# Prompt attention by pairs of heads: two heads' products issued in turn, in one loop

### What is the reference?

```python
# B = 1, S = 1024, H = 8, Dh = 64; branches (window, dilation): (128, 1), (512, 4), (2048, 16)
def attention_prompt(q, k, v):
    parts = [dilated_branch_prompt(q, k, v, d, w // d) for (w, d) in ATT_BRANCHES]
    out = combine_branches(parts).astype(q.dtype)
    ...
# inside a branch, over the keys it can see:
    s = jnp.where(valid, q . k, -jnp.inf)
    m = jnp.max(s, axis=-1)
    p = jnp.exp(s - m[..., None])
    l = jnp.sum(p, axis=-1)
    acc = p . v
# combine: weights exp(m - max m) over the branches; sum(w * acc) / sum(w * l)
```

### What does the change do?

Blocks of the two heads of a pair become one step t of a single loop over all 32 tiles (4 pairs, 8 query tiles). TensorE issues the score products, the value products and the products with ones of the two heads in turn; transposes stay one head after the other. Probabilities, transposed probabilities and the small per-row values have four buffers in place of two. Scores of step t + 1 wait until the scores of both heads of step t are read; values of both heads raise one semaphore together. The waits no longer need the starting counts and the outer loop.

```diff
-        probs = at(word, 2, SEQ); word += 2 * SEQ
-        turned = at(word, 2, SEQ); word += 2 * SEQ
+        probs = at(word, 4, SEQ); word += 4 * SEQ
+        turned = at(word, 4, SEQ); word += 4 * SEQ
...
         @block.tensor
         def _(pe):
...
+            def scores(t):
+
+                pair, i = divmod(t, TT)
+                if t >= 1:
+                    pe.wait_ge(scores_read, 2 * t)
+                for s in range(0, width[2 * t], 512):
+                    e = min(width[2 * t], s + 512)
+                    for half in range(2):
+                        r = slice(64 * half, 64 * half + 64)
+                        last = pe.matmul(psum[:, 2 * half + s // 512, 0:e - s], feat_q[r, pair, i * P:(i + 1) * P],
+                                         feat_k[r, pair, s:e], start=True, stop=True)
+                        if e == width[2 * t]:
+                            last.then_inc(scores_ready, 1)
+
+            def turn(n):
+                pe.wait_ge(exp_ready, n + 1)
+                for b in range(pieces[n]):
+                    piece = before[n] + b
+                    if piece >= 2:
+                        pe.wait_ge(piece_copied, piece - 1)
+                    for k in range(4 * b, min(width[n] // P, 4 * b + 4)):
+                        last = pe.transpose(psum[:, 4 + piece % 2, (k % 4) * P:(k % 4 + 1) * P],
+                                            probs[:, n % 4, k * P:(k + 1) * P], m["ident"])
+                    last.then_inc(piece_ready, 1)
+
+            def values(t):
+                pair, i = divmod(t, TT)
+                pe.wait_ge(piece_copied, before[2 * t + 2])
+                if t >= 2:
+                    pe.wait_ge(out_copied, t - 1)
+                for k in range(i + 1):
+                    for half in range(2):
+                        pe.matmul(psum[64 * half:64 * half + 64, 6 + t % 2, 0:P],
+                                  at(V0 + k * 512 + pair * P + 64 * half, 64),
+                                  turned[:, 2 * (t % 2) + half, k * P:(k + 1) * P], start=k == 0, stop=k == i)
+                pe.wait_ge(share_ready, 2 * t + 2)
+                for half in range(2):
+                    last = pe.matmul(psum[64 * half:64 * half + 64, 6 + t % 2, P:2 * P], m["ones"][:, 0:64],
+                                     shares[:, 2 * (t % 2) + half, :], start=True, stop=True)
+                last.then_inc(values_ready, 1)
+
+            scores(0)
+            for t in range(TILES):
+                if t + 1 < TILES:
+                    scores(t + 1)
+                turn(2 * t)
+                turn(2 * t + 1)
+                if t >= 1:
+                    values(t - 1)
+            values(TILES - 1)
...
         @block.vector
...
+            for t in range(TILES):
+                add_bias(2 * t)
+                add_bias(2 * t + 1)
+                if t >= 1:
+                    share(2 * t - 2)
+                    share(2 * t - 1)
+                if t >= 2:
+                    scale_out(t - 2)
...
         @block.scalar
...
+            for t in range(TILES):
+                exps(2 * t)
+                exps(2 * t + 1)
+                copy_pieces(2 * t)
+                copy_pieces(2 * t + 1)
```

More of the change, by code:

```diff
@@ L418, in attend_prompt @@
         bias = m["bias"]
-        probs = at(word, 2, SEQ); word += 2 * SEQ
-        turned = at(word, 2, SEQ); word += 2 * SEQ
+        probs = at(word, 4, SEQ); word += 4 * SEQ
+        turned = at(word, 4, SEQ); word += 4 * SEQ
         feat_q, feat_k = m["feat"][:, FQ], m["feat"][:, FK]
-        shares = at(word, 2, P); word += 2 * P
+        shares = at(word, 4, P); word += 4 * P
         spread = at(word, 2, P); word += 2 * P
[L424 to L427, removed]
+        top = at(word, 4, 1); word += 4
+        neg_top = at(word, 4, 1); word += 4
+        total = at(word, 4, 1); word += 4
+        inv = at(word, 4, 1); word += 4
         assert word <= BIAS0
@@ L438, in attend_prompt @@
         block = c.enter_context(nc.Block())
[L440 to L444, removed]
+        TILES = H // 2 * TT
+        BLOCKS = 2 * TILES
+        width = [(n // 2 % TT + 1) * P for n in range(BLOCKS)]
+        pieces = [1 if w <= 512 else 2 for w in width]
         before = [sum(pieces[:n]) for n in range(BLOCKS + 1)]
-        PIECES = before[-1]
-        SPARE = 4
         @block.sync
@@ L456, in _ @@
         def _(pe):
[L457 to L503, removed]
@@ L505, in _ @@
+            scores(0)
[7 more added lines that the diff above has]
+            values(TILES - 1)
         @block.vector
         def _(dve):
-            dve.sem_inc(scores_read, 2)
-            dve.wait_ge(bias_loaded, 16)
[L510 to L548, removed]
@@ new lines, in add_bias @@
+            def add_bias(n):
+                w = width[n]
+                dve.wait_ge(scores_ready, n + 1)
+                if n >= 4:
+                    dve.wait_ge(piece_copied, before[n - 3])
+                scores = psum[:, 2 * (n % 2):2 * (n % 2) + 2, :].rearrange("p a b -> p (a b)")
+                dve.tensor_tensor_reduce(probs[:, n % 4, 0:w], scores[:, 0:w],
+                                         bias[:, SEQ - w:SEQ], 1.0, LOWEST, ALU.add, ALU.max,
+                                         top[:, n % 4, :]).then_inc(scores_read, 1)
+                dve.drain()
+                dve.tensor_scalar(neg_top[:, n % 4, :], top[:, n % 4, :], -1.0, None, ALU.mult).then_inc(max_ready, 1)
@@ new lines, in share, with scale_out @@
+            def share(n):
+                dve.wait_ge(exp_ready, n + 1)
+                if n >= 4:
+                    dve.wait_ge(values_ready, n // 2 - 1)
+                dve.reciprocal(inv[:, n % 4, :], total[:, n % 4, :])
+                dve.drain()
+                dve.tensor_scalar(shares[:, n % 4, :], m["ident"], inv[:, n % 4, :], None,
+                                  ALU.mult).then_inc(share_ready, 1)
+            def scale_out(t):
+                pair, i = divmod(t, TT)
+                dve.wait_ge(values_ready, t + 1)
+                dve.tensor_copy(spread[:, t % 2, :], psum[:, 6 + t % 2, P:2 * P])
+                dve.drain()
+                dve.tensor_tensor(at(XT0 + i * P + pair * T, P), psum[:, 6 + t % 2, 0:P],
+                                  spread[:, t % 2, :], ALU.mult).then_inc(out_copied, 1)
@@ L550, in _ @@
+            dve.wait_ge(bias_loaded, 16)
+            for t in range(TILES):
[6 more added lines that the diff above has]
+                    scale_out(t - 2)
+            share(BLOCKS - 2)
+            share(BLOCKS - 1)
+            scale_out(TILES - 2)
+            scale_out(TILES - 1)
         @block.scalar
         def _(act):
-            act.sem_inc(piece_copied, SPARE)
@@ L554, in _ @@
[L554 to L577, removed]
@@ new lines, in exps, with copy_pieces @@
+            def exps(n):
+                act.wait_ge(max_ready, n + 1)
+                act.activation(probs[:, n % 4, 0:width[n]], probs[:, n % 4, 0:width[n]], ACT.Exp,
+                               bias=neg_top[:, n % 4, :], accum_out=total[:, n % 4, :]).then_inc(exp_ready, 1)
+            def copy_pieces(n):
+                if n >= 4:
+                    act.wait_ge(values_ready, n // 2 - 1)
+                for b in range(pieces[n]):
+                    s, e = 512 * b, min(width[n], 512 * b + 512)
+                    act.wait_ge(piece_ready, before[n] + b + 1)
+                    act.copy(turned[:, n % 4, s:e],
+                             psum[:, 4 + (before[n] + b) % 2, 0:e - s]).then_inc(piece_copied, 1)
```

### What did one profiled run look like?

How to read it: one execution, slowest core, us unless ns; L and a number is a source line. 1 busy time by engine, 2 the same in 40 slices (tenths; PEclk the granted TensorE clock), 3 DMA queues, 4 the chain that set the end, 5 groups by cost and what they waited for, 6 DMA issues and landing times. The chain is left out here.

```text
span 3634.0 us, 54589 instructions
## 1 busy us (share of the span) xinstructions
PE 3381.6 (93%) x20435; PEld 2046.0 (56%) x20435; DVE 2581.0 (71%) x5334; ACT 1309.6 (36%) x2581; POOL 1028.2 (28%) x1074
## 2 busy tenths in 40 slices
PE   7999998869899988799999999997899999999997
PEld 4668664246546654465655555554455555555554
DVE  4222443145442369999999999996888888888887
ACT  3000343132120012367767677663222222222222
POOL 0000000000000000488999989993111111111110
PEclk9999889977799999999999999999999999999998
DMA  3220933542342235478887788879877887788874
GB/s 140 93 98 24 344 120 147 194 163 93 108 161 74 74 125 190 147 249 279 285 291 263 275 279 283 289 257 377 345 289 285 298 299 294 285 298 297 295 283 155
DMA packets 213104, 803.41 MB, mean 221 GB/s; under 512 B 33824, under 2 KB 92320, under 8 KB 169088
## 3 DMA queue, kind: packets, MB, share of 16 engines
q1 hardware_dynamic: 176000, 531.81, 40.5%
q0 software_dynamic: 36864, 268.45, 21.0%
HBM read 665.19 MB, written 201.98 MB: 239 GB/s over the span
## 5 line engine op out<-in xcount | busy, mean ns | idle before, releaser
L1670 PE MATMUL psum<-arena 128*128 128x400 f16 x6144 | 1095.8, 336 | 53.8 <-DVE arena L1718 53.4
L2027 PE MATMUL psum<-arena 128*128 128x400 f16 x6144 | 1049.6, 332 | 27.9 <-DVE arena L2073 27.9
L1670 PEld LDWEIGHTS psum<-arena 128*128 128x128 f16 x6144 | 597.0, 99 | 481.0 <-DVE arena L1718 62.6
L2027 PEld LDWEIGHTS psum<-arena 128*128 128x128 f16 x6144 | 596.5, 97 | 481.0 <-DVE arena L2073 28.3
L1642 POOL TENSOR_SCALAR arena<-arena 128x128 f16<-128x128 f16 x800 | 712.2, 904 | 54.1 <-DVEq L1848 26.3
L116 POOL DMA_INDIRECT arena<-in_experts,arena x256 | 304.1, 1188 | 1176.1 <-DVE arena L149 1079.3
L135 ACT ACTIVATE arena<-arena 128x1 f32<-128x1 f32 x256 | 51.6, 202 | 932.8 <-DVE arena L128 932.7
L149 DVE SCALAR_TENSOR_TENSOR arena<-arena 128x1024 f32<-128x1024 f32 x256 | 331.8, 1296 | 18.6 <-issue 2.8
L2080 DVE TENSOR_TENSOR arena<-arena,psum 128x800 f32<-128x800 f32 x256 | 252.0, 984 | 108.2 <-PE psum L2027 108.2
L128 DVE CUSTOM_DVE_ANT_0 arena<-arena 128x1024 f32<-128x1024 f32 x256 | 311.3, 1219 | 16.2 <-DMA arena<-in_experts,arena 15.3
L1899 ACT ACTIVATE arena<-arena 128x128 f16<-128x128 f16 x800 | 245.1, 388 | 88.9 <-DVE arena L1856 88.7
(11 more groups left out here) (230 smaller groups left out, 3741.1 us busy)
## 6 DMA issues: line engine op xcount, KB each, us to landing
arena<-in_u_feat SPq DMA_DIRECT2D x128, 512.0 KB, 6.7
arena<-in_experts SPq DMA_DIRECT2D x128, 512.0 KB, 5.3
scratch_acts<-arena SPq DMA_DIRECT2D x128, 400.0 KB, 4.1
arena<-scratch_gates SPq DMA_DIRECT2D x32, 1600.0 KB, 7.7
arena<-scratch_acts SPq DMA_DIRECT2D x128, 400.0 KB, 6.7
scratch_gates<-arena SPq DMA_DIRECT2D x48, 1024.0 KB, 6.8
out_k_win_sample<-in_cache_k SPq DMA_DIRECT2D x32, 1022.0 KB, 21.7
out_v_win_sample<-in_cache_v SPq DMA_DIRECT2D x32, 1022.0 KB, 21.2
```

Source lines behind the costliest of these rows:

```text
L1670: last = pe.matmul(psum[:, 2 * p + k, 0:SLD], w[:, s, q, :], xs[:, q, k * SLD:(k + 1) * SLD], start=q == 0 and w is u_hi and xs is x_hi, s ...
L2027: last = pe.matmul(psum[:, 2 * (n % BANKS) + i, 0:SLD], w[:, s, k, q * P:(q + 1) * P], hs[:, s, k, i * SLD:(i + 1) * SLD], start=k == 0 an ...
```

### How long did it take before?

| | |
|---|---|
| time, median of 3 runs (lowest to highest) | 3620.8 us (3616.18 to 3634.34) |
| span of the profiled execution, which is its own time | 3634.0 us |
| TensorE busy, whole span | 3381.6 us (93%) |
| VectorE, ScalarE busy, whole span | 2581.0 us (71%), 1309.6 us (36%) |
| prompt attention: first score product starts | 364.93 us |
| prompt attention: last product with ones starts | 593.81 us |
| from 340 to 589 us: TensorE, VectorE, ScalarE busy | 242.43, 105.28, 90.75 us of 249.00 |
| the same stretch: granted TensorE clock | 0.89 |
| score products (L465), TensorE busy by width 512, 384, 256, 128 | 57.8, 16.7, 11.7, 6.5 us |
| value products (L487), products with ones (L493) | 82.9, 27.6 us |
| transposes (L477) | 49.8 us |

### What did the forecast say?

TensorE was taken to bound prompt attention (some 229 us); halving scores, values and sums saves about 100 us, leaving some 150 us of TensorE. With waits the stage takes about 162 us, 67 less: 3553 us, range 3532 to 3592.

### What happened to the run time?

The kernel now needs 2.4% less time.

The changed kernel takes 3544.65 us (median of 4 runs, 3540.08 to 3549.43), the kernel before 3627.57 us (median of 4 runs, 3616.18 to 3638.27): a ratio of 0.9763, 95% interval 0.9733 to 0.9793. That is some 83 us or 2.4% less, and inside the range forecast. The executions of the kernel before fall into two groups, up to 3624 us and from 3628 us on, so its median moves by some 10 us from one set of runs to the next.

A forecast was written before the change was run, and what follows sets the result against it.

The forecast's parts named there:

- TensorE sets the time of the stage: Prompt attention, some 229 us: TensorE idles little, VectorE and ScalarE are busy under half; what the stage gains goes to the end.
- Halves by columns overlap: Values and sums, 64 columns per head: products of the two heads overlap fully, read from starts 0.05 to 0.06 us apart.
- Halves by rows overlap too: Score products, 64 rows of the array per head: assumed to overlap fully as well, with no row showing it.
- The sum: TensorE in prompt attention: scores 92.7 us, values and sums 110.5 us; at half, about 100 us saved.
- What is left: Prompt attention after the change: some 150 us of TensorE, transposes (49.8 us) staying; the stage expected at about 162 us.
- The clock may fall more often: Prompt attention: the granted clock, 0.89 in this stage, may fall more often when TensorE waits; no separate size given.
- VectorE limits the narrow tiles: Prompt attention per tile: VectorE's chain takes 3 to 4 us in narrow tiles, 5 in the widest against TensorE's some 6.
- the way to a slower kernel: Prompt attention: paired halves do not overlap and waiting scores expose VectorE's chain; then about 3640 us; chance of slower 0.04.

### Why was the prediction right?

The cause of the gain is that TensorE works on the two heads of a pair at the same time, each in its own half of the array. With the order of issue, the loop and the buffers of the changed kernel kept and both heads put into the same half, the kernel took 3610.36 us in place of 3544.65: 65.7 of the 83 us are this overlap. The rest goes mostly with the clock, as far as the profiles tell. The mechanism forecast is the one that acted; that the time came within 9 us of the forecast is in part luck, since two terms were sized wrong and the clock's share went the other way.

- **TensorE sets the time of the stage, and a shorter stage is a shorter kernel.** Right. The stage fell from 229 to 138 us in the profiled executions, and what follows it took 3040 us before and 3036 us after.

- **Halves by columns overlap.** This was read from a place where two heads met in the kernel before, 0.05 to 0.06 us between starts (the end of the loop's first pass is a second one); right. The 576 value products took 38.7 us of TensorE in two halves and 70.2 us in one half, with 7 us of the stage at half clock in both. With the columns alone put into one half the kernel took 3578.01 us, 33.4 us more. The Trainium skill, "TensorEngine Tiling (Array Packing)", section Tiling Modes, says that different tiles of the array can load weights and multiply in parallel, and its overview gives up to 2 times for a dimension of at most 64; the trace agrees, with 70.2 / 38.7 = 1.8 here.

- **Halves by rows overlap too.** This was assumed without a row. It held: the widest step's eight score records took 1.99 us in two halves and 3.70 us in one, and with the rows alone put into one half the kernel took 3575.96 us, 31.3 us more, of which some 5 us are, by estimate, a longer stretch at half clock in that kernel (17 us against 7).

- **The sum: half of 92.7 us of scores and of 110.5 us of values and ones, some 100 us of TensorE.** This term was mis-sized. Those durations held some 54 us at half clock. With 7 us at half clock and without overlap scores take 73.8 us and values with ones 89.9 us; with overlap 43.3 and 51.4, somewhat more than half. So the overlap removed 69 us of TensorE's busy time, not 100, and 65.7 us of the kernel's time.

- **What is left: 150 us of TensorE and 12 us in which it waits, 162 us for the stage.** The first was too high. It added up busy times of groups, and the end of one group overlaps the start of the next: before, the groups add up to 253 us in a stage of 229. Now they add up to 137 us in a stage of 138 in which TensorE stood still for some 15 (9.6 us before transposes, 5.1 before scores). Halving the scores, values and ones and taking 100 us from the 229 would have left 129, not 150, so this error and the one above worked against each other. The waits were sized about right.

- **The clock may fall more often.** Wrong in direction, and it helped to make up for the saving that was put too high. In the profiled executions the stage had the clock at half (1.2 GHz) for about 54 us before and 7 us after; TensorE got through 29 products in 10 us at a granted clock of 0.50 and 54 at 0.94, so 47 us less at half clock are, by estimate, some 23 us of time. The profiled execution before is one of the long ones, so against its median this is less. It is no effect of the overlap: with both heads in the same half it was 7 us as well, and that kernel was still 0.58% (0.38 to 0.77%) faster than the kernel before. One pass over all pairs, block after block, took 3621.54 us, a ratio of 0.9989 (0.9976 to 1.0002), and had the clock at half for 31 us, all at the start of the stage. Against it the steps of two heads without overlap show 24 us less at half clock, 12 us of time, and a stage that is 15 us shorter (201 against 216 us). The other kernels with steps of two heads had 10 to 17 us at half clock, so the 7 us are no fixed value; why such steps get the full clock back earlier was not tried. The seam between the two passes bears on some executions only: of the kernel before, 10 of 17 took up to 3624 us, like the kernel without the seam, and 7 took 3628 us and more, at a lower mean clock. The kernel with both heads in the same half was faster than the short ones too, by some 9 us (3610.36 against 3619.6 us, the median of the short ones timed beside it).

- **VectorE limits the narrow tiles at 3 to 4 us a step, TensorE the widest at 6.** The widest was right, 5.96 us. The narrow ones were limited by VectorE, as said, but some are shorter: from one step's scores to the next it took 2.4 us at width 384 and 3.6 us at 512, and both times the next scores waited for VectorE's reduction (0.28 and 0.89 us). The prediction named no wait for ScalarE: in the wide steps the second head's transposes waited for its copies, 16 times and 9.3 us in the stage.

- **That the next scores wait for both heads' reads would expose VectorE.** This was the way to a slower kernel, and it cost little: the scores waited for the reductions 8 times in the stage, 4.5 us together.

A finding bears on where such a gain may be had without a change of order. With the halves kept but, within a step, all score and all value products of one head issued before those of the other, the kernel took 3565.03 us, and only 20.4 us of the overlap were lost. The scores overlapped in full, with four records of one head before four of the other; the values overlapped in part (58.0 us, against 38.7 in turn and 70.2 in one half), with up to 16 records of one head before those of the other. No record of the ones started ahead of more than three value records that precede it in the program. In the kernel before, whole groups of transposes and of other products stood between those of the two heads; that this kept them from overlapping is likely, but no run tried it. The Trainium skill, "TensorE: Matmul & The Clock Gate", section Step-by-step, holds that matmuls stay in program order and only weight loads are pulled ahead. The trace differs, and the measurement decides: in a step of width 768 a product with ones started at 513.12 us, ahead of value products at 513.23 and 513.34 us that precede it in the program, and which, by the order of the starts, lie in the other half.

### What carries over to other kernels?

Where a product fills 64 rows or 64 columns of the array, put independent products of the same shape into the other half and issue them next to each other, in turn; a union of busy time that falls while the mean length stays is the sign that they overlap. Before taking half of a duration as the gain, divide out the clock: look at the granted clock in stretches of about 10 us, since TensorE looks fully busy at half clock, and take the duration from a stretch at full clock. A pipeline that runs dry between passes of a loop may cost more than its wait, where the clock falls behind it: in the profiled execution of the kernel before, 1.6 us of standing still were followed by 20 us at half clock, though by the times not every execution pays this.

### What did the runs show of the hardware?

- Overlap by rows and by columns is worth about the same: with one of them taken away the kernel took 31.3 us (rows; some 5 of them the clock) and 33.4 us (columns) more, with both 65.7 us.
- The overlap does not need strict alternation: TensorE started records in a free half ahead of earlier ones of the other half, but of the ones never ahead of more than three value records. Four records of one head before four of the other still overlapped in full (27.1 us against 27.0), up to 16 before 16 only in part (58.0 us against 38.7).
- At the start of the stage the clock stayed at 1.2 GHz for 31 and 34 us in the two profiled kernels that work in blocks of one head, and for 7 to 17 us in the five that work in steps of two heads, though TensorE was busy for 9.85 to 10.00 us of the 10 us from 370 to 380 us in all of them.
